# Sample stick-breaking attention: matmuls of four samples interleaved, four turned key tiles instead of two

## The chip, the cores and the metric

The kernel runs on one core of a Trainium2 chip. The metric is the device time of one whole execution in microseconds (us), lower is better; the kernel before took 3508.71 us, the median of three runs from 3504.46 to 3512.13.

## The reference

One step of a one-layer decoder trunk, float32, for a prompt (1024 rows) and 8 samples of 8 new rows, each sample with 4096 rows of past. Three branches read the normalised input: RWKV-7 mixing, stick-breaking attention, dilated window attention. They are gated and merged, and a convolutional feed-forward block follows. The change touches the stick-breaking attention of the samples alone (4 heads of 64, keys and values in pages of 128 rows that a page table names):

```
z = q.k / sqrt(64) + bias_h                      for every past and new key
log_keep = log_sigmoid(-z), 0 where the key is not before the query
att = exp(log_sigmoid(z) + sum of log_keep over the keys between)
out = att @ v
```

## The kernel before

`build` runs stages one after another, with a barrier between them; `stage_branch_b` calls `b_sample`, the stage of the change, about 1304 to 1673 us of the profile. Nothing of another stage overlaps with it.

The 8 samples form two groups (`grp`) of four (`i` = 0 to 3, `GB` = 4). The four samples of a group share the 128 partitions: sample i has rows 32i to 32i+31 (4 heads by 8 queries, `HQ` = 32). The 4096 past keys of a sample are 8 chunks (`c`, `NC` = 8) of 4 pages (512 keys, `CW`). Below, chunk n counts through both groups, 0 to 15. Each engine runs its own list in order; counters (`s[...]`) hold them together.

The score part, for each chunk:
- Keys are loaded into `kp`, one place per sample and page, so the pages of the next chunk may come only when the old ones are turned (`load_keys` waits on `tp`, counter of turned samples). SP's queue issues 9 of the 16 pages, ACT's queue 7: of sample 0 one, of samples 1, 2 and 3 two each (`ACT_KEYS`). Each issue reads the page number first (`value_load`, L1509).
- PE `turn` (L1572): eight 128x128 transposes of one sample's chunk into PSUM banks 0 to 3, two banks a sample. It waits for the pages and for `kt`, the copy of the sample two before.
- DVE copies the turned keys to `kT` (L1718), which before has two places (i % 2).
- PE `score` (L1581): two f32 matmuls of one sample, 128x32 weights from `qz`, 512 columns of `kT`, into the sample's 32 rows of PSUM bank 4. In the profile each f32 matmul is two records. The order is turn(c,0), score(c-1,3), turn(c,1), score(c,0), turn(c,2), score(c,1), turn(c,3), score(c,2).
- DVE `scores` (L1709, called L1720) evicts bank 4 for all four samples into `x`, after its copy of sample 0 of the next chunk.
- ACT runs, in a loop over c: the key loads of chunk c, then `soft_chunk(c-1)`: it waits for that chunk's `x` and makes three activations of it (L1643). DVE follows with `sp` (L1692).
At the end of a group DVE makes the running sum (L1727) and a subtraction (L1730) over 4160 columns, PE meanwhile gets no more copies. ACT takes the exponential (L1651).

The value part, per group: for each chunk PE transposes `x` (L1609), DVE copies it to `aT` (L1763, two places), and PE multiplies it with the value pages (L1622): four f32 matmuls a sample (one a page, 256 columns), accumulated in the sample's rows of one bank. A ninth, small piece uses the new rows (`kvt`). The pages stand in `vp`, again one place per sample and page. After its last page a sample counts up `pv` (L1626), and `load_values` of that sample's next chunk waits for just that count (L1525). SP issues 6 of a chunk's 16 value pages, ACT 6, POOL 4 (L1504).

Of the kernel before, what the change touches and what calls it, by code (L numbers as in the profile page):

```python
# [22 lines left out]
P = 128  # L23
# [421 lines left out]
def wait_apart(eng, sem, value, tick):  # L445


    eng.wait_ge(sem, value)
    eng.sem_inc(tick)
# [842 lines left out]
def stage_branch_b(g):  # L1292


    nc, a = g.nc, g.a
    w_in = a["w_in"][0].rearrange("(k p) f -> p k f", p=P)
    with ExitStack() as ctx:
        g.qb = ctx.enter_context(nc.sbuf_tensor("qb", [P, 6, T], F32))
        project(g, "bp", w_in[:, :, A_COLS:A_COLS + SB_COLS], 6, g.qb)
        g.kvt = ctx.enter_context(nc.sbuf_tensor("kvt", [P, SEQ // P + 1, 512], F32))  # L1300
        b_prompt(g)
        b_sample(g)
# [163 lines left out]
def b_sample(g):  # L1466
# [4 lines left out]
    nc, a, V_ = g.nc, g.a, g.nc.vector  # L1471
    NG, GB = 2, NB // 2
    HQ = SBH * NQ
    UP = 4
    NC, CW = NPAGE // UP, UP * P
    NK = PAST + TS
    with ExitStack() as ctx:
        sb = lambda name, shape, dt=F32: ctx.enter_context(nc.sbuf_tensor(f"bs_{name}", shape, dt))
        kp, vp = sb("kp", [P, GB, UP, 256]), sb("vp", [P, GB, UP, 256])
        kT = sb("kT", [P, 2, 2, CW])  # L1480
        pt = sb("pt", [1, NB * NPAGE], I32)
        qz = sb("qz", [P, 2, NB, HQ])
        x, l = sb("x", [P, NG, NK]), sb("l", [P, NG, NK])
# [15 lines left out]
        s = {n: g.sem(f"bs_{n}") for n in names}  # L1499
# [36 lines left out]
        with nc.Block() as block:  # L1536
            @block.sync
            def _(eng):
                eng.dma_start(pt[:, :], a["page_table"].rearrange("b n -> (b n)").rearrange("(a n) -> a n", a=1)).then_inc(s["pt"], 16)
                eng.dma_start(hide[:, :, :], a["c_new"]).then_inc(s["c"], 16)  # L1540
                eng.dma_start(hot[:, :], a["c_hot"]).then_inc(s["c"], 16)
                eng.wait_ge(s["pt"], 16)
                chunks(eng, lambda grp, c: load_keys(eng, "sync", grp, c, SYNC_KEYS))
                chunks(eng, lambda grp, c: load_values(eng, "sync", grp, c, SYNC_VALUES))
# [8 lines left out]
            @block.tensor  # L1553
            def _(eng):
                eng.wait_ge(s["q"], 4)

                for b in range(NB):
                    grp, i = b // GB, b % GB
                    for p in range(2):
                        mm = nc.tensor.matmul(g.ps[HQ * i:HQ * i + HQ, 5, grp * TS:(grp + 1) * TS], qz[:, p, b, :],  # L1560
                                              g.qb[:, 2 + p, SEQ:T], start=(p == 0), stop=(p == 1))
                mm.then_inc(s["zn"], 1)

                def turn(grp, c, i, new):

                    n = GB * (NC * grp + c) + i
                    wait_apart(eng, s_k[i], 16 * UP * (NC * grp + c + 1), s["pe"])
                    if not (new and i < 2):
                        wait_apart(eng, s["kt"], n - 1, s["pe"])
                    for p in range(2):  # L1570
                        for k in range(UP):
                            mm = nc.tensor.transpose(g.ps[:, 2 * (i % 2) + p, k * P:(k + 1) * P],  # L1572
                                                     kp[:, i, k, p * P:(p + 1) * P], g.ident)
                    mm.then_inc(s["tp"], 1)

                def score(grp, c, i, new):
                    wait_apart(eng, s["kt"], GB * (NC * grp + c) + i + 1, s["pe"])
                    if i == 0 and not new:
                        wait_apart(eng, s["x"], NC * grp + c + 1, s["pe"])
                    for p in range(2):  # L1580
                        mm = nc.tensor.matmul(g.ps[HQ * i:HQ * i + HQ, 4, :], qz[:, p, GB * grp + i, :],  # L1581
                                              kT[:, i % 2, p, :], start=(p == 0), stop=(p == 1))
                    mm.then_inc(s["z"], 1)

                def body(grp, c, leads):

                    new = grp == 0 and leads
                    for i in range(GB):
                        turn(grp, c, i, new)
                        if i:  # L1590
                            score(grp, c, i - 1, new)
                        elif not leads:
                            score(grp, c - 1, GB - 1, False)
                for grp in range(NG):
                    body(grp, 0, True)
                    with eng.Fori(1, NC) as c:
                        body(grp, c, False)
                    score(grp, NC - 1, GB - 1, False)

                for grp in range(NG):  # L1600
                    eng.wait_ge(s["am"], grp + 1)
                    for c in range(NC + 2):
                        if c <= NC:
                            n = c + (NC + 1) * grp
                            if n >= 2:
                                eng.wait_ge(s["ac"], n - 1)
                            for k in range(UP if c < NC else 1):
                                w = P if c < NC else TS
                                mm = nc.tensor.transpose(g.ps[0:w, 4 + n % 2, k * P:(k + 1) * P],  # L1609
                                                         x[:, grp, c * CW + k * P:c * CW + k * P + w], g.ident)  # L1610
                            mm.then_inc(s["at"], 1)
                        if c >= 1:
                            n = c - 1 + (NC + 1) * grp
                            eng.wait_ge(s["ac"], n + 1)
                            for i in range(GB):
                                if c <= NC:
                                    eng.wait_ge(s_v[i], 16 * (UP - 1) * (NC * grp + c))
                                    eng.wait_ge(s_vp[i], 16 * (NC * grp + c))
                                for k in range(UP if c <= NC else 1):
                                    rows = P if c <= NC else TS  # L1620
                                    rhs = vp[:, i, k, :] if c <= NC else g.kvt[0:TS, SEQ // P, 256:512]
                                    mm = nc.tensor.matmul(g.ps[HQ * i:HQ * i + HQ, 6 + grp, 0:256],  # L1622
                                                          aT[0:rows, n % 2, k * P + HQ * i:k * P + HQ * i + HQ], rhs,
                                                          start=(c == 1 and k == 0), stop=(c == NC + 1),
                                                          skip_group_check=True)
                                mm.then_inc(s["pv"], 1)  # L1626

                    eng.wait_ge(s["ot"], grp + 1)
                    for p in range(2):
                        mm = nc.tensor.transpose(g.ps[:, 2 * grp + p, 0:P], o[:, grp, p * P:(p + 1) * P], g.ident)  # L1630
                    mm.then_inc(s["o"], 1)
# [42 lines left out]
            def _(eng):  # L1674
# [30 lines left out]

                def scores(grp, c):

                    wait_apart(eng, s["z"], GB * (NC * grp + c + 1), s["dve"])
                    V_.tensor_scalar(x[:, grp, bass.ds(c * CW, CW)], g.ps[:, 4, :], HD ** -0.5, bias[:, :], ALU.mult,  # L1709
                                     ALU.add).then_inc(s["x"], 1)  # L1710

                def body(grp, c, leads):
                    for i in range(GB):
                        n = GB * (NC * grp + c) + i
                        wait_apart(eng, s["tp"], n + 1, s["dve"])
                        if not (grp == 0 and leads and i < 2):
                            wait_apart(eng, s["z"], n - 1, s["dve"])
                        V_.tensor_copy(kT[:, i % 2], g.ps[:, 2 * (i % 2):2 * (i % 2) + 2, :]).then_inc(s["kt"], 1)  # L1718
                        if i == 0 and not leads:
                            scores(grp, c - 1)  # L1720

# [18 lines left out]
                with eng.Fori(1, NC) as c:  # L1740
                    body(0, c, False)
                    sp_chunk(0, c - 1)
                scores(0, NC - 1)
                body(1, 0, True)
                sp_chunk(0, NC - 1)
                sums(0)
                with eng.Fori(1, NC) as c:
                    body(1, c, False)
                    sp_chunk(1, c - 1)
                scores(1, NC - 1)  # L1750
                hide_attention(0)
                sp_chunk(1, NC - 1)
                sums(1)
                for grp in range(NG):
                    for c in range(NC + 1):
                        n = c + (NC + 1) * grp
# [923 lines left out]
```

## Time and profile before

| | |
|---|---|
| median of three runs | 3508.71 us |
| profiled execution, first to last instruction | 3502.8 us |
| score part of `b_sample` | about 1312.7 to 1533 us |
| value part of `b_sample` | about 1533.7 to 1671.6 us |

The profiled execution's span is 5.91 us under the median of the runs, which also hold what lies around it. A timeline row has start, length, engine, line, operation, destination and source, a count of merged instructions and in brackets the idle time before. A matmul's length holds its way through the array, so back-to-back matmuls start closer than they last. PEclk is the granted share of TensorE's full 2.4 GHz; it is 1.00 or 0.50 (1.2 GHz) at a time.

### The profile page before, as it was taken

What the parts mean: (1) busy time and instruction counts of PE and PEld (TensorE: products, weight loads), DVE (VectorE), ACT (ScalarE), POOL (GpSimd) and SP (SyncE); (2) the same over time, 40 slices, a digit from 0 to 9 for tenths busy, and PEclk for the clock granted to TensorE, in tenths of its full rate; (3) what the DMA queues carried; (4) which work ended last, traced back from release to release, by engine and by line L of the source; (5) the groups of instructions that cost most, each with busy time, mean ns of one, the idle gap of its engine ahead of it and who ended that gap; (6) DMA issues with size and microseconds to landing.
All of it is one profiled execution on the core that took longest, in us unless ns stands there. A gap on an engine that the chain in (4) does not pass through costs nothing. (4 is left out here: it accounts for less than half of the span.)

```text
span 3502.8 us, 45032 instructions
## 1 busy us (share of the span) xinstructions
PE 2899.5 (83%) x16239; PEld 2422.7 (69%) x16239; DVE 1217.7 (35%) x1745; ACT 530.5 (15%) x958; POOL 550.5 (16%) x475
## 2 busy tenths in 40 slices
PE   4881889887838989877795979997949999999995
PEld 3881777876528334333684869996939999999994
DVE  3237421431241555630037011111135335254343
ACT  2012110110011551110012100010022102021012
POOL 1210100000001000012100011221123323233230
PEclk8895866876669899989897789998979999999997
DMA  3130700000022006557411241112101111111111
GB/s 112 43 128 0 265 1 1 0 0 16 4 98 64 12 21 183 153 164 237 150 48 53 109 140 45 45 38 77 36 18 42 40 46 45 45 42 40 45 33 59
DMA packets 248361, 236.44 MB, mean 67 GB/s; under 512 B 21784, under 2 KB 238593, under 8 KB 246418
## 3 DMA queue, kind: packets, MB, share of 16 engines
q1 hardware_dynamic: 196356, 167.98, 15.5%
q10 hardware_dynamic: 48816, 58.47, 5.1%
q0 software_dynamic: 3072, 8.39, 0.8%
q8 instruction: 77, 1.26, 0.2%
q14 instruction: 40, 0.33, 0.0%
HBM read 211.51 MB, written 45.11 MB: 73 GB/s over the span
## 5 line engine op out<-in xcount | busy, mean ns | idle before, releaser
L129 PE MATMUL ps<-ml,fu_wh 128*128 128x352 f32 (+1 forms) x1056 | 346.1, 328 | 46.8 <-POOL fu_wl L123 46.8
L131 PE MATMUL ps<-mh,fu_wl 128*128 128x352 f32 (+1 forms) x1056 | 345.7, 327 | 0.0
L130 PE MATMUL ps<-mh,fu_wh 128*128 128x352 f32 (+1 forms) x1056 | 345.5, 327 | 0.0
L123 POOL TENSOR_TENSOR fu_wl<-fu_wt,fu_wh 128x1024 fp32r<-128x1024 f32 (+2 forms) x76 | 179.1, 2357 | 378.2 <-DVE fu_wh L118 378.2
L129 PEld LDWEIGHTS ps<-ml,fu_wh 128*128 128x128 f32 x1056 | 199.2, 189 | 47.4 <-POOL fu_wl L123 47.4
L129 PE MATMUL ps<-mx_l,wgh 128*128 128x352 f32 (+1 forms) x576 | 195.9, 340 | 23.8 <-DMA mx_l<-scr_xl 23.8
L130 PEld LDWEIGHTS ps<-mh,fu_wh 128*128 128x128 f32 x1056 | 199.7, 189 | 0.0
L131 PEld LDWEIGHTS ps<-mh,fu_wl 128*128 128x128 f32 x1056 | 198.9, 188 | 0.0
L129 PE MATMUL ps<-al,fu_wh 128*128 128x384 f32 x528 | 176.3, 334 | 26.9 <-POOL al L123 26.9
L131 PE MATMUL ps<-mx_h,wgl 128*128 128x352 f32 (+1 forms) x576 | 189.3, 329 | 0.0
L130 PE MATMUL ps<-mx_h,wgh 128*128 128x352 f32 (+1 forms) x576 | 189.2, 328 | 0.0
L131 PE MATMUL ps<-ah,fu_wl 128*128 128x384 f32 x528 | 175.4, 332 | 0.0
L130 PE MATMUL ps<-ah,fu_wh 128*128 128x384 f32 x528 | 174.8, 331 | 0.0
L1622 PE MATMUL ps<-bs_vp,bs_aT 128*32 128x256 f32 x512 | 102.2, 399 | 40.6 <-DMA bs_vp<-in_cache_sb_v 19.5
L1581 PE MATMUL ps<-bs_kT,bs_qz 128*32 128x512 f32 x256 | 122.4, 602 | 14.4 <-DVE bs_x L1709 11.8
L129 PEld LDWEIGHTS ps<-mx_l,wgh 128*128 128x128 f32 x576 | 109.6, 190 | 27.3 <-issue 16.4
L2522 DVE TENSOR_SCALAR o<-o,cw,par 128x1104 f32<-128x1104 f32 x44 | 37.6, 855 | 258.9 <-ACT o L2495 176.3
L129 PEld LDWEIGHTS ps<-al,fu_wh 128*128 128x128 f32 x528 | 101.5, 192 | 28.0 <-POOL al L123 28.0
L2543 DVE TENSOR_TENSOR x<-x,ps 128x352 f32<-128x352 f32 (+3 forms) x96 | 45.4, 528 | 207.3 <-PE ps L131 207.3
L130 PEld LDWEIGHTS ps<-mx_h,wgh 128*128 128x128 f32 x576 | 109.9, 191 | 2.1
L1622 PEld LDWEIGHTS ps<-bs_vp,bs_aT 128*32 128x32 f32 x512 | 47.9, 114 | 90.8 <-DMA bs_vp<-in_cache_sb_v 21.8
L131 PEld LDWEIGHTS ps<-mx_h,wgl 128*128 128x128 f32 x576 | 109.2, 190 | 0.0
(435 smaller groups left out, 5804.0 us busy)
## 6 DMA issues: line engine op xcount, KB each, us to landing
fu_wt<-in_w_up SPq DMA_DIRECT2D x44, 512.0 KB, 3.8
bs_kp<-in_cache_sb_k SPq DMA_DIRECT2D x144, 128.0 KB, 2.4
out_win_sample<-in_cache_win SPq DMA_DIRECT2D x8, 2040.0 KB, 37.5
bs_kp<-in_cache_sb_k ACTq DMA_DIRECT2D x112, 128.0 KB, 2.7
bs_vp<-in_cache_sb_v SPq DMA_DIRECT2D x96, 128.0 KB, 3.4
bs_vp<-in_cache_sb_v ACTq DMA_DIRECT2D x96, 128.0 KB, 3.0
wgt<-in_w_in SPq DMA_DIRECT2D x24, 512.0 KB, 4.0
fu_wt<-in_w_down SPq DMA_DIRECT2D x24, 384.0 KB, 3.4
```

Of the source, the lines that this page charges most:

```text
L123: return eng.tensor_tensor(dst.bitcast(F32R), x, xh, ALU.subtract)
L129: nc.tensor.matmul(out, wh, xl, start=start, stop=False)
L130: nc.tensor.matmul(out, wh, xh, start=False, stop=False)
L131: return nc.tensor.matmul(out, wl, xh, start=False, stop=stop)
L1581: mm = nc.tensor.matmul(g.ps[HQ * i:HQ * i + HQ, 4, :], qz[:, p, GB * grp + i, :], kT[:, i % 2, p, :], start=(p == 0), stop=(p == 1))
L1622: mm = nc.tensor.matmul(g.ps[HQ * i:HQ * i + HQ, 6 + grp, 0:256], aT[0:rows, n % 2, k * P + HQ * i:k * P + HQ * i + HQ], rhs, start=(c == ...
L2522: V_.tensor_scalar(cv[:, h, 0:E], u[:, h, 0:E], col(g.cw[:, 0], h, j), col(g.cb, h, j), ALU.mult, ALU.add).then_inc(s["t0"], 1)
L2543: ins = V_.tensor_tensor(d, d, g.ps[:, 3 * h + c, 0:n], ALU.add)
```

## The change

`kT` has four places. All score matmuls of a chunk stand together (`scores`), p outside and sample inside, after the second turn of the next chunk; one count of `z` a chunk instead of four. DVE's copy of sample 0 waits for them. In the value part the page loop goes outside and the sample loop inside, so the waits for all four samples' pages come first and all four counts of `pv` come with the last page. The loads on SP, ACT and POOL are as before.

```diff
-        kT = sb("kT", [P, 2, 2, CW])
+        kT = sb("kT", [P, GB, 2, CW])
...
-                def score(grp, c, i, new):
-                    wait_apart(eng, s["kt"], GB * (NC * grp + c) + i + 1, s["pe"])
-                    if i == 0 and not new:
+                def scores(grp, c, new):
+                    wait_apart(eng, s["kt"], GB * (NC * grp + c + 1), s["pe"])
+                    if not new:
                         wait_apart(eng, s["x"], NC * grp + c + 1, s["pe"])
                     for p in range(2):
-                        mm = nc.tensor.matmul(g.ps[HQ * i:HQ * i + HQ, 4, :], qz[:, p, GB * grp + i, :],
-                                              kT[:, i % 2, p, :], start=(p == 0), stop=(p == 1))
+                        for i in range(GB):
+                            mm = nc.tensor.matmul(g.ps[HQ * i:HQ * i + HQ, 4, :], qz[:, p, GB * grp + i, :],
+                                                  kT[:, i, p, :], start=(p == 0), stop=(p == 1), skip_group_check=True)
                     mm.then_inc(s["z"], 1)
-                def body(grp, c, leads):
-                    new = grp == 0 and leads
+                def body(grp, c, leads, second=False):
                     for i in range(GB):
-                        turn(grp, c, i, new)
-                        if i:
-                            score(grp, c, i - 1, new)
-                        elif not leads:
-                            score(grp, c - 1, GB - 1, False)
+                        if i == 2 and not leads:
+                            scores(grp, c - 1, grp == 0 and second)
+                        turn(grp, c, i, grp == 0 and leads)
...
-                    score(grp, NC - 1, GB - 1, False)
+                    scores(grp, NC - 1, False)
...
-                                for k in range(UP if c <= NC else 1):
+                            last_k = (UP if c <= NC else 1) - 1
+                            for k in range(last_k + 1):
+                                for i in range(GB):
...
-                                mm.then_inc(s["pv"], 1)
+                                    if k == last_k:
+                                        mm.then_inc(s["pv"], 1)
...
-                        if not (grp == 0 and leads and i < 2):
-                            wait_apart(eng, s["z"], n - 1, s["dve"])
-                        V_.tensor_copy(kT[:, i % 2], g.ps[:, 2 * (i % 2):2 * (i % 2) + 2, :]).then_inc(s["kt"], 1)
+                        if i == 0 and not (grp == 0 and leads):
+                            wait_apart(eng, s["z"], NC * grp + c, s["dve"])
+                        V_.tensor_copy(kT[:, i], g.ps[:, 2 * (i % 2):2 * (i % 2) + 2, :]).then_inc(s["kt"], 1)
                         if i == 0 and not leads:
                             scores(grp, c - 1)
```

## Rows read from the trace of the kernel before

**Rows 1.** Page, part 1: busy time, share of the span, instructions.
```profile
PE 2899.5 (83%) x16239; PEld 2422.7 (69%) x16239; DVE 1217.7 (35%) x1745; ACT 530.5 (15%) x958; POOL 550.5 (16%) x475
```
**Rows 2.** Busy by stretch: length, PE, PEld, DVE, ACT, POOL, PEclk, DMA share, GB/s.
```profile
1328.30:1398.00 69.70, 68.87 (x289) 29.18 (x288) 37.49 (x36) 11.35 (x18) 0.00 (x0) 1.00 0.60 180
1433.20:1504.30 71.10, 70.25 (x288) 29.37 (x288) 37.38 (x36) 11.34 (x18) 0.00 (x0) 0.98 0.55 167
1542.00:1598.00 56.00, 47.79 (x245) 23.15 (x245) 3.88 (x7) 3.67 (x1) 13.57 (x26) 1.00 0.82 251
1616.00:1672.00 56.00, 44.49 (x245) 21.64 (x244) 4.02 (x7) 0.00 (x0) 12.87 (x24) 1.00 0.78 239
```
**Rows 3.** Timeline of one chunk of the score part, around one eviction of scores.
```profile
1348.61 1.90 PE L1581 MATMUL ps<-bs_kT,bs_qz 128*32 128x512 f32 x4
1350.45 1.09 PE L1572 MATMUL ps<-cf,bs_kp 128*128 128x128 f32 x8
1350.77 0.75 DVE L1709 TENSOR_SCALAR bs_x<-ps,bs_bias 128x512 f32 x1 [0.53 <-PE ps L1581]
1351.74 0.63 ACT L1643 ACTIVATE bs_l<-bs_x  x1 [9.48 <-PE ps L1572]
1351.80 1.23 DVE L1718 COPY bs_kT<-ps 128x1024 f32<-128x1024 f32 x1 [0.28 <-PE ps L1572]
1353.48 1.09 PE L1572 MATMUL ps<-cf,bs_kp 128*128 128x128 f32 x8
1354.50 1.05 PE L1581 MATMUL ps<-bs_kT,bs_qz 128*32 128x512 f32 x2
```
**Rows 4.** Timeline of ACT's queue, two windows that begin alike.
```profile
1355.12 2.79 ACTq L1511 DMA_DIRECT2D bs_kp<-in_cache_sb_k  x3
1355.12 7.64 ACTq L1511 DMA_DIRECT2D bs_kp<-in_cache_sb_k  x7
```
**Rows 5.** Timeline of SP's queue: key pages, then value pages.
```profile
1310.93 19.20 SPq L1511 DMA_DIRECT2D bs_kp<-in_cache_sb_k  x16
1351.54 10.18 SPq L1511 DMA_DIRECT2D bs_kp<-in_cache_sb_k  x9
1362.99 0.34 SPq L1511 DMA_DIRECT2D bs_kp<-in_cache_sb_k  x1
1491.36 10.33 SPq L1511 DMA_DIRECT2D bs_kp<-in_cache_sb_k  x9
1502.63 0.33 SPq L1511 DMA_DIRECT2D bs_vp<-in_cache_sb_v  x1
1538.26 5.34 SPq L1511 DMA_DIRECT2D bs_vp<-in_cache_sb_v  x5
1617.72 6.83 SPq L1511 DMA_DIRECT2D bs_vp<-in_cache_sb_v  x6
1624.22 2.08 SPq L1511 DMA_DIRECT2D bs_vp<-in_cache_sb_v  x2
```
**Rows 6.** DMA issues, median us to landing; last, L1511's of 1280 to 1720.
```profile
bs_kp<-in_cache_sb_k SPq DMA_DIRECT2D x63, 128.0 KB, 2.5
bs_kp<-in_cache_sb_k ACTq DMA_DIRECT2D x46, 128.0 KB, 2.8
bs_vp<-in_cache_sb_v SPq DMA_DIRECT2D x32, 128.0 KB, 3.4
...
DMA to landing us min/median/max: 1.9/2.9/4.2
```
**Rows 7.** Timeline: 32 score matmul records for the new keys, 8 samples.
```profile
1305.77 0.69 PE L1560 MATMUL ps<-qb,bs_qz 128*32 128x64 f32 x32 [2.63 <-DVE bs_qz L1679]
L1560 PE MATMUL ps<-qb,bs_qz x32: 219/219/243, 1305.8 to 1306.2; 128*32 128x64 f32 x32
```
**Rows 8.** Timeline of DVE at the evictions that open and close the loops.
```profile
1327.55 0.75 DVE L1709 TENSOR_SCALAR bs_x<-ps,bs_bias 128x512 f32 x1 [0.54 <-PE ps L1581]
1397.19 0.75 DVE L1709 TENSOR_SCALAR bs_x<-ps,bs_bias 128x512 f32 x1 [0.54 <-PE ps L1581]
1418.04 8.82 DVE L1727 TENSOR_TENSOR_SCAN bs_l<-cf,bs_l 128x4160 f32<-128x4160 f32 x1
1431.31 1.22 DVE L1718 COPY bs_kT<-ps 128x1024 f32<-128x1024 f32 x1
1432.44 0.74 DVE L1709 TENSOR_SCALAR bs_x<-ps,bs_bias 128x512 f32 x1
1503.53 0.75 DVE L1709 TENSOR_SCALAR bs_x<-ps,bs_bias 128x512 f32 x1 [0.55 <-PE ps L1581]
```
**Rows 9.** Timeline at a granted clock of 0.50: a turn, scores, values.
```profile
1315.01 1.86 PE L1572 MATMUL ps<-cf,bs_kp 128*128 128x128 f32 x8 [0.34 <-DMA bs_kp<-in_cache_sb_k]
1316.80 1.90 PE L1581 MATMUL ps<-bs_kT,bs_qz 128*32 128x512 f32 x4
1433.33 3.26 PE L1581 MATMUL ps<-bs_kT,bs_qz 128*32 128x512 f32 x4 [11.69 <-DVE bs_x L1709]
...
1534.16 0.18 PEld L1622 LDWEIGHTS ps<-bs_vp,bs_aT 128*32 128x32 f32 x1 [0.25 <-issue]
1534.58 0.18 PEld L1622 LDWEIGHTS ps<-bs_vp,bs_aT 128*32 128x32 f32 x1 [0.25 <-issue]
```
**Rows 10.** Value part: one chunk, DVE's copies, line L1622 with its waits.
```profile
1566.79 3.68 PE L1622 MATMUL ps<-bs_vp,bs_aT 128*32 128x256 f32 x16
1536.29 1.07 PE L1622 MATMUL ps<-bs_vp,bs_aT 128*32 128x256 f32 x4
1566.90 0.69 DVE L1763 COPY bs_aT<-ps 128x512 f32<-128x512 f32 x1 [7.45 <-PE ps L1609]
1582.41 0.69 DVE L1763 COPY bs_aT<-ps 128x512 f32<-128x512 f32 x1 [7.18 <-PE ps L1609]
L1622 PE MATMUL ps<-bs_vp,bs_aT x512: 376/379/636, 1533.7 to 1670.6; 128*32 128x256 f32 x171
L1622 PE MATMUL ps<-kvt,bs_aT x16: 375/388/400, 1598.3 to 1671.2; 64*32 64x256 f32 x16
```
**Rows 11.** Stretches in which the granted clock was 0.50, same columns as Rows 2.
```profile
1425.90:1436.00 10.10, 2.67 (x4) 0.54 (x4) 8.38 (x5) 1.89 (x3) 0.00 (x0) 0.50 0.10 28
1603.40:1610.20 6.80, 5.25 (x19) 2.79 (x20) 0.00 (x0) 0.00 (x0) 1.00 (x3) 0.50 0.73 228
```

More of the change, by code:

```diff
@@ L1574, in turn @@
                     mm.then_inc(s["tp"], 1)
-                def score(grp, c, i, new):
-                    wait_apart(eng, s["kt"], GB * (NC * grp + c) + i + 1, s["pe"])
-                    if i == 0 and not new:
+                def scores(grp, c, new):
+                    wait_apart(eng, s["kt"], GB * (NC * grp + c + 1), s["pe"])
+                    if not new:
                         wait_apart(eng, s["x"], NC * grp + c + 1, s["pe"])
                     for p in range(2):
-                        mm = nc.tensor.matmul(g.ps[HQ * i:HQ * i + HQ, 4, :], qz[:, p, GB * grp + i, :],
-                                              kT[:, i % 2, p, :], start=(p == 0), stop=(p == 1))
+                        for i in range(GB):
+                            mm = nc.tensor.matmul(g.ps[HQ * i:HQ * i + HQ, 4, :], qz[:, p, GB * grp + i, :],
+                                                  kT[:, i, p, :], start=(p == 0), stop=(p == 1), skip_group_check=True)
                     mm.then_inc(s["z"], 1)
-                def body(grp, c, leads):
-                    new = grp == 0 and leads
+                def body(grp, c, leads, second=False):
                     for i in range(GB):
-                        turn(grp, c, i, new)
-                        if i:
-                            score(grp, c, i - 1, new)
-                        elif not leads:
-                            score(grp, c - 1, GB - 1, False)
+                        if i == 2 and not leads:
+                            scores(grp, c - 1, grp == 0 and second)
+                        turn(grp, c, i, grp == 0 and leads)
                 for grp in range(NG):
                     body(grp, 0, True)
-                    with eng.Fori(1, NC) as c:
+                    if grp == 0:
+                        body(grp, 1, False, True)
+                    with eng.Fori(1 if grp else 2, NC) as c:
                         body(grp, c, False)
-                    score(grp, NC - 1, GB - 1, False)
+                    scores(grp, NC - 1, False)
                 for grp in range(NG):
@@ L1706, in scores @@
                 def scores(grp, c):
-                    wait_apart(eng, s["z"], GB * (NC * grp + c + 1), s["dve"])
+                    wait_apart(eng, s["z"], NC * grp + c + 1, s["dve"])
                     V_.tensor_scalar(x[:, grp, bass.ds(c * CW, CW)], g.ps[:, 4, :], HD ** -0.5, bias[:, :], ALU.mult,
```

## The prediction, made before the changed kernel ran

> **What bounds the kernel now.** I read the page first: PE is busy 83% of the span [rows 1], but that is a mean over stages with a barrier between them, so what counts is the stage of the change. The busy times by stretch then split it. In the score part PE is busy 68.87 of 69.70 us, in the value part 47.79 of 56.00, with the DMA engines at 0.82 [rows 2]. So the score part looks PE-bound and the change looks like a gain. The timelines of the queues say something else.
>
> Score part: evictions of scores end at 1328.30 and, six chunks later, at 1397.94, so a chunk takes 69.64 / 6 = 11.61 us; in the second group (1503.53+0.75-1433.18) / 6 = 11.85, its first being slow after the stall [rows 8]. PE's part is four times a turn and a score, 1350.45 to 1353.48 or some 2.9 us each, about 11.5 [rows 3]. But SP's queue needs 11.45 us a chunk for its nine issues (1351.54 to 1362.99), in the second group 11.27 from the last nine to the next [rows 5]: it has no slack to speak of. ACT takes 7.64 us for its seven, 3.60 between the end of an eviction (1351.52) and its next issue (1355.12), so some 11.3 [rows 3, 4]. Three engines stand within 3% of each other.
>
> Value part: a chunk takes 15.51 / 2 = 7.76 us from copy to copy in group 0 [rows 10], and the whole part 1533.7 to 1671.6, 137.9 us. SP's first issue of one chunk is at 1617.72, that of the next is the second of the row at 1624.22, so at 1624.22+2.08-0.34 = 1625.96: 8.24 us apart [rows 5]. The part is load-bound, and it reaches this rate only because the four samples are staggered: while PE multiplies sample 1, the pages of sample 0 are being fetched.
>
> **The change, part by part.**
>
> *Matmuls side by side.* Do four matmuls on different 32 columns of the array run at once? For the new keys 32 records of 64 columns take 0.69 us in all [rows 7]. A 512-column record starts 0.43 us after the one before, as four last 1.90 and two 1.05 [rows 3], so 64 columns are 0.053 us, and 32 in a row would take 1.7 us. Without the length of the last one, 0.22, the row leaves 0.47 [rows 7]: 3.6 at once. So I take the 16 score records as four steps, 1.90 us, the length of one sample's four [rows 3], instead of 7.3; the value records of a chunk as eight steps: 16 records last 3.68 us, 0.38 of it the last, so 0.22 a step, and eight are 7 x 0.22 + 0.38 = 1.9 us, instead of 6.9 [rows 10].
>
> The Trainium skill, "TensorEngine Tiling (Array Packing)", Theoretical Speedup, says that small weights of 32 columns or fewer can run up to four at a time; by it alone PE's score part would be some 5.4 us a chunk shorter and the kernel 16 x 5.4 = 86 us faster. Rows 7 agree with the rule. What it leaves out is who feeds PE.
>
> *Score part: a longer ring.* The scores of chunk c now stand behind the turn of sample 1 of chunk c+1, and they are one lump. Follow the eviction x(c-1). ACT waits for it, makes its activations, and only then issues its pages of chunk c+1: 3.60 us to the first issue [rows 3, 4]. PE needs sample 1's second page from this queue, the third issue: (2.79-0.34) = 2.45 later [rows 4]. Landing 2.8 [rows 6]. PE starts: between 0 and 0.3 (the longest gap from a matmul's end to DVE, 1350.51 to 1350.77, is 0.26 [rows 3]); I take 0.15. Turn to first score 1.02 (1353.48 to 1354.50). Scores 1.90, to DVE 0.26 [rows 3]. DVE now must copy sample 0 after the scores and before the eviction, since the copy waits for `z`: 1.13 from copy to eviction, then 0.75 [rows 8]. Sum: 3.60+2.45+2.8+0.15+1.02+1.90+0.26+1.13+0.75 = 14.06 us, and that is x(c). In the kernel before the same ring ran over sample 0 (no 2.45) and the copy stood beside the score (no 1.13): 10.5, hidden under 11.6. That cover is gone. Queued behind ACT's wait are its seven key loads, and PE waits for those. SP (11.45) is then idle part of the time.
>
> *The clock.* In 14.06 us PE has 4 turns and the scores, 6.0 us, with a pause of some 3.5 us between the turn of sample 3, over some 2.9 after the eviction, and sample 0's page at 3.60+2.8. After such thinning the granted clock fell to 0.50 at 1425.9 (busy 2.67 of 10.10 there) and at 1603.4 [rows 11]. At 0.50 a turn lasts 1.79 instead of 1.02 (1315.01 to 1316.80) and scores, partly in it, 3.26 instead of 1.90 [rows 9]. In the ring that is 14.06+0.77+1.36 = 16.2. I take 15.4, nearer to the slow end, since the pause falls just before the ring's turn.
>
> *Sum of the score part.* Twelve periods (x(0) to x(6), x(8) to x(14)): 12 x 15.4 = 184.8, before 69.64+71.10 = 140.7 [rows 8]: +44. The first eviction: SP's 14th page is issued about 1310.93 + 9 x 1.26 = 1322.3 [rows 5], +2.5+0.15+1.02+1.90+0.26+1.13+0.75 = 1330.0 instead of 1328.3: +1.7. Between the groups DVE's sum needs only the turns of the next chunk, not its scores: from x(6) 3.60, six more issues 6.5 to 7.3, landing 2.8, turn and copy 2.6, `sp` 0.7, so 16.5 instead of 20.1 (1397.94 to 1418.04 [rows 8]): -3.5. What follows x(14) (ACT's value loads, exponential, DVE's 13 us) stays. Total +42.
>
> *Value part: the stagger is lost.* All `pv` counts now come with the last page, and PE waits for all four samples before the first matmul; `vp` has one place. So load and multiply take turns. From the end of a matmul to SP's first issue 0.90 (1536.29+1.07 to 1538.26 [rows 5, 10]); to its sixth 6.83-0.33 = 6.50 [rows 5]; landing 3.4 with busy queues, 2.5 with less [rows 6], I take 3.0; start 0.15; the matmuls 1.9, and at a clock of 0.50, where steps are 0.43 apart [rows 9], 7 x 0.43 + 0.63 = 3.6. A period is 12.45 or 14.2 us instead of about 8. PE works 2 to 4 us in 12 to 14, so I take 13.9. ACT's six and POOL's four end before SP's. Transposes and `aT` copies lie under the loads. 15 periods (7 and 8) are 208.5, the first chunk 3.6, two pieces for the new keys 1.0 each: 214, before 137.9 [rows 10]: +76.
>
> The Trainium skill, "Trainium Kernel Development and Optimization", Best Practices, asks to double-buffer so that DMA and compute overlap. It speaks against this edit: one place per page was enough only while samples took turns. The trace agrees, in that PE worked 85% of the value part with single places [rows 2].
>
> The wider `kT` and the fewer counts cost nothing by themselves. Sum: +42+76 = +118 us on the profiled 3502.8, as on the median, which lies 5.9 above it: 3508.7+118 = 3627.
>
> **The rivals.**
> 1. *Both rings, but the rest of the stage hides one* (8%). If key pages came early enough, only the value part would pay: 3508.7+76 = 3585; if PE's queue still overlapped value chunks, only the score part: 3551. Against: single places in `kp` and `vp`.
> 2. *Faster: only queues bind* (5%). If ACT kept its lead of some 3 us because evictions came earlier than I have them (scores 5.4 us shorter), PE's saving would be cut off by SP's 11.45 instead of 11.61, and value chunks by 8.2. That would be 14 x 0.16 plus the first chunks of either part, 4 us each (6.9-1.9): -5 to -10, about 3501. It decides from the point where an eviction comes less than 11.45-3.6 = 7.8 us after ACT's first page is issued; my ring gives 10.5.
> 3. *PE's saving taken whole* (2%): the 5.4 us of each chunk, 7.3 less 1.9, and PE the only bound: 3508.7-86 = 3423. The Tiling page of the Trainium skill is on its side. SP's spacing forbids it.
> 4. *Not side by side with 512 and 256 columns* (5%). Then scores take 7.0 and values 7.0 in the rings: periods 19.2 and 17.6, +91-2 and 15 x 17.6+9-138 = +135: 3733. Rows 7 speak against it, with smaller shapes.
>
> **How the numbers follow.** Forecast 80%. Its own ends: landings of 1.9 (the shortest [rows 6]) and 2.5, clock full: 13.2 and 11.95 us, +17 and +45, so 3571; landings 0.6 longer and clock 0.50 throughout: 16.8 and 15.0, +60 and +93, so 3662. I give 3572 to 3665. No change can be told within 0.2% (7 us). Faster holds rivals 2 and 3 in most part, 6%; same 1%; slower 93%.
>
> **What would show it.** Evictions L1709 15 us apart and SP's key issues with waits; ACT's idle time before its activation short or none; L1581 records starting in fours; L1622 in bursts of 32 within 2 to 4 us, 13 to 14 us apart, each after a wait on DMA, with the granted clock near 0.50. Wrong it would be if evictions stay 11.5 us apart, if pages of the next value chunk are issued before the burst ends, or if the records don't overlap.

## The result, and the profile after

The changed kernel takes 3635.47 us (median; 3633.81 to 3636.75) against 3509.45 before (3504.46 to 3512.13; four runs, of which three gave the 3508.71 above): ratio 1.0361, 95% interval 1.0346 to 1.0375, 126 us slower. The profiled execution spans 3633.9 us, 131.1 more than before. From SP's first key page to the first value matmul it needs 274.9 us (before 227.2), from there to the last one 220.3 (before 137.5): 47.7 + 82.8 = 130.5 us, so the whole difference of the two profiled executions lies in the changed stage. (The medians differ by 5 us less, since the profiled execution before was 6.7 us under its median and this one 1.6.) Of the run before_places below, one execution of five took 3663.86 us, in a slower state of the chip; its ratio is of the other four.

The busy times by stretch, with the columns of [rows 2], two stretches of the score part and two of the value part:
```profile
1330.00:1422.20 92.20, 54.46 (x286) 32.64 (x283) 35.09 (x37) 11.35 (x18) 0.00 (x0) 0.70 0.47 139
1453.20:1548.40 95.20, 57.71 (x287) 34.57 (x286) 35.23 (x37) 11.35 (x18) 0.00 (x0) 0.65 0.46 134
1593.00:1667.00 74.00, 24.02 (x204) 12.27 (x208) 3.60 (x6) 3.67 (x1) 10.73 (x20) 0.59 0.47 142
1708.00:1780.00 72.00, 22.39 (x180) 11.08 (x180) 3.46 (x5) 0.00 (x0) 10.73 (x20) 0.57 0.49 146
```
PE went from 99% busy to 59% in the score part and from 85% to 32% in the value part, the granted clock from 1.00 to a mix of 0.50 and 1.00, the DMA share of the value part from 0.82 to 0.47. No engine is busy most of the time. This is what a ring of waits looks like: a circle of steps through several engines, each of which can start only when the one before it is done.

**The score ring.** Rows from the timeline of one chunk after (L1713 is the eviction, L1722 the copy of turned keys, L1583 the scores, L1647 ACT's activations):
```profile
1344.33 0.74 DVE L1713 TENSOR_SCALAR bs_x<-ps,bs_bias 128x512 f32 x1
1345.29 0.63 ACT L1647 ACTIVATE bs_l<-bs_x  x1 [12.94 <-DVE bs_x L1713]
1348.67 7.55 ACTq L1511 DMA_DIRECT2D bs_kp<-in_cache_sb_k  x7
1351.08 1.94 PE L1572 MATMUL ps<-cf,bs_kp 128*128 128x128 f32 x8 [3.67 <-DMA bs_kp<-in_cache_sb_k]
1353.58 1.94 PE L1572 MATMUL ps<-cf,bs_kp 128*128 128x128 f32 x8 [0.56 <-DMA bs_kp<-in_cache_sb_k]
1355.45 0.20 PEld L1583 LDWEIGHTS ps<-bs_kT,bs_qz 128*32 128x32 f32 x8 [0.33 <-issue]
1355.45 3.64 PE L1583 MATMUL ps<-bs_kT,bs_qz 128*32 128x512 f32 x16
1356.31 0.20 PEld L1583 LDWEIGHTS ps<-bs_kT,bs_qz 128*32 128x32 f32 x4 [0.66 <-issue]
1357.16 0.20 PEld L1583 LDWEIGHTS ps<-bs_kT,bs_qz 128*32 128x32 f32 x4 [0.66 <-issue]
1359.27 1.22 DVE L1722 COPY bs_kT<-ps 128x1024 f32<-128x1024 f32 x1 [9.89 <-PE ps L1583]
1360.41 0.74 DVE L1713 TENSOR_SCALAR bs_x<-ps,bs_bias 128x512 f32 x1
```
Read it as a circle: eviction ends 1345.07, ACT's first page 3.60 later, turn of sample 1 at 1353.58 (4.91 later, held by a DMA), scores 1.87 later, 3.64 long, copy 0.18 after them, eviction 1.14 later and 0.74 long: 16.08 us, from end to end of the evictions. Every step either waits for the one before it or stands behind it in its engine's own list. Over the six periods of the first group the same steps last 3.60, 4.90 (2.41 to the third issue, 2.20 landing, 0.29 to PE's start), 1.87, 3.05, 1.33 (hop and copy) and 0.74 us on average, together 15.48; the scores alone differ much, 2.07 to 3.64 us by the clock, and in this chunk they take the longest. The weight loads show the four column groups: four loads every 0.85 us, all 16 records in 3.64.

**The value ring**, rows from the timeline of one chunk (L1625 the value matmuls, L1610 transposes; the view ends within the last row's burst):
```profile
1593.26 3.64 PE L1625 MATMUL ps<-bs_vp,bs_aT 128*32 128x256 f32 x32 [10.01 <-DMA bs_vp<-in_cache_sb_v]
1596.83 1.12 PE L1610 MATMUL ps<-cf,bs_x 128*128 128x128 f32 x4
1597.75 6.69 SPq L1511 DMA_DIRECT2D bs_vp<-in_cache_sb_v  x6
1597.79 6.48 ACTq L1511 DMA_DIRECT2D bs_vp<-in_cache_sb_v  x6
1607.45 1.46 PE L1625 MATMUL ps<-bs_vp,bs_aT 128*32 128x256 f32 x9 [9.51 <-DMA bs_vp<-in_cache_sb_v]
```
Matmuls end 1596.90, SP's first page 0.85 later, its sixth 6.36 after that, PE starts 3.34 after the sixth, 3.64 of matmuls: 14.19 us. Over the seven periods of the first group the three steps behind a burst last 0.85 to 0.89, 6.34 to 6.36 and 3.31 to 3.99 us. In [rows 10] the same work took 7.8 us, with PE and queues working at once.

### The profile page after: what moved, and what is told of

It is laid out like the page before. It is cut to its first block and busy times, and to the rows that moved or that the text cites. A ratio compares the mean times of both kernels' runs of the same rounds, so it can differ in the third digit from the quotient of the medians.

```text
span 3633.9 us, 44889 instructions
## 1 busy us (share of the span) xinstructions
PE 2823.6 (78%) x16239; PEld 2416.1 (66%) x16239; DVE 1213.6 (33%) x1745; ACT 530.7 (15%) x958; POOL 550.5 (15%) x475
## 3 DMA queue, kind: packets, MB, share of 16 engines
q1 hardware_dynamic: 196356, 167.98, 14.9%
## 5 line engine op out<-in xcount | busy, mean ns | idle before, releaser
L1625 PE MATMUL ps<-bs_vp,bs_aT 128*32 128x256 f32 x512 | 57.4, 626 | 163.0 <-DMA bs_vp<-in_cache_sb_v 148.4
L1572 PE MATMUL ps<-cf,bs_kp 128*128 128x128 f32 x512 | 99.5, 361 | 100.0 <-DMA bs_kp<-in_cache_sb_k 64.5
L1572 PEld LDWEIGHTS ps<-cf,bs_kp 128*128 128x128 f32 x512 | 80.9, 188 | 133.3 <-issue 133.2
L1625 PEld LDWEIGHTS ps<-bs_vp,bs_aT 128*32 128x32 f32 x512 | 25.3, 168 | 187.1 <-issue 172.1
L1722 DVE COPY bs_kT<-ps 128x1024 f32<-128x1024 f32 x64 | 76.9, 1219 | 137.9 <-PE ps L1583 118.7
```

What stands on the lines that cost most here:

```text
L1722: V_.tensor_copy(kT[:, i], g.ps[:, 2 * (i % 2):2 * (i % 2) + 2, :]).then_inc(s["kt"], 1)
```

## The experiments

Evictions are given as the mean distance, in us, of the first seven evictions of the chunk loop, the parts as above; both are from the profiled execution. The kernel before, run beside each of them, took 3505.7 to 3509.3 us. One profile is a rough measure of the score part: the change, scores_only, warm_values and value_places have the same one, and it took 274.9, 272.5, 267.9 and 279.0 us.

| run | us | ratio to before (95%) | evictions | score part | value part |
|---|---|---|---|---|---|
| before (profile) | 3509.45 | 1 | 11.61 | 227.2 | 137.5 |
| the change | 3635.47 | 1.0361 (1.0346, 1.0375) | 15.48 | 274.9 | 220.3 |
| scores_only | 3548.22 | 1.0127 (1.0108, 1.0145) | 15.61 | 272.5 | 137.4 |
| values_only | 3588.16 | 1.0240 (1.0221, 1.0259) | 11.61 | 230.3 | 220.3 |
| scores_first | 3586.33 | 1.0228 (1.0207, 1.0248) | 11.70 | 224.2 | 219.0 |
| scores_after_one | 3608.64 | 1.0291 (1.0274, 1.0308) | 13.61 | 244.4 | 220.8 |
| warm_values | 3614.56 | 1.0308 (1.0288, 1.0327) | 14.81 | 267.9 | 207.1 |
| sample_outside | 3641.17 | 1.0383 (1.0365, 1.0400) | 15.10 | 271.7 | 228.3 |
| value_places | 3531.67 | 1.0065 (1.0047, 1.0082) | 15.92 | 279.0 | 112.8 |
| both_mended | 3484.21 | 0.9929 (0.9912, 0.9947) | 12.18 | 227.6 | 111.7 |
| before_places | 3478.50 | 0.9914 (0.9899, 0.9929) | 11.61 | 227.2 | 105.9 |
| pool_keys | 3461.23 | 0.9871 (0.9856, 0.9887) | 10.96 | 205.8 | 114.6 |
| best | 3456.71 | 0.9853 (0.9836, 0.9869) | 11.01 | 208.8 | 105.7 |
| pool_keys_not_interleaved | 3475.76 | 0.9902 (0.9885, 0.9918) | 11.61 | 227.0 | 105.4 |

**scores_only, values_only.** Each has one half of the change's diff.

> The score matmuls interleaved and four kT places as in the change, the value part as before. Two rings (my theory): the score part alone pays, evictions of scores about 15.4 us apart, value chunks about 8 us; time near 3509 + 47 = 3556 us. Rival, that the interleaving of matmuls costs only in the value part (one place of vp) and the score part is as fast as before: 3509 us or a little less. Rival, the clock: with the value part dense again its granted clock is 1.00 there, and the score part keeps stretches of 0.50.

> The value matmuls interleaved, with all waits first and all counts last, the score part as before. Two rings: value chunks 14.4 us apart, evictions of scores 11.6 us; time near 3509 + 81 = 3590 us, and the two gains over before of this and the run with the scores alone add up to the change's 126 us. If the parts hide one another, the sum of the two is larger or smaller than 126 by more than 10 us.

+42 and +82 us over the kernel before beside them (forecast 47 and 81), together 123.5 of the change's 126: the two rings are separate and add up. The first rival (score part free) falls. Busy times of scores_only, same columns, score part and value part:
```profile
1330.00:1421.20 91.20, 55.13 (x278) 32.96 (x276) 33.37 (x35) 10.09 (x16) 0.00 (x0) 0.66 0.46 138
1583.00:1640.00 57.00, 47.37 (x253) 23.12 (x253) 4.21 (x8) 3.67 (x1) 13.45 (x25) 1.00 0.80 246
```
The clock of 0.66 belongs to the score ring alone; with the value order of before that part is back at 1.00 and 137.4 us.

**scores_first, scores_after_one.** Only the place of the lump moves:
```diff
-                        if i == 2 and not leads:
+                        if i == 0 and not leads:   # scores_first; i == 1 in scores_after_one
                             scores(grp, c - 1, grp == 0 and second)
```


> The change, but PE makes the scores of chunk c-1 before the turn of sample 0 of chunk c instead of after that of sample 1. The ring over ACT's key pages is then two chunks long. Two rings: evictions fall from 15.4 to 11.5 to 12 us apart (SP's nine issues bind), ACT waits less, time near 3635 - 45 = 3590 us. Rival, that DVE's copy behind the scores or the low clock makes the 15.4: the copy still stands behind the scores, evictions stay above 14 us, time above 3620 us.

> The change, but the scores of chunk c-1 stand after the turn of sample 0 of chunk c (not after that of sample 1). The ring over ACT then needs only ACT's first page, 2.45 us earlier. Two rings: evictions 15.4 - 2.45, less what the clock gives back, so 12.3 to 13 us apart; 12 periods give 29 to 37 us, time near 3602 us. Rival, that any place of the lump gives the same period (DVE's copy and the clock bind): 15 us and 3635 us.

Measured 3586.33 and 3608.64 us, where 3590 and 3602 were expected. The period goes 15.48, 13.61, 11.70 as the lump moves ahead of one turn and of both. This is the test of the score ring: DVE's copy stands behind the scores in all three, and still the loss goes (the score part even takes 224.2 us, 3 less than before). What ties is which of ACT's pages the scores wait for. Moving past one turn gave 1.87 of the 2.45 us expected from the two issues, so the period missed its forecast of 12.3 to 13. The ring of scores_after_one, from an eviction that ends at 1336.77:
```profile
1340.38 7.53 ACTq L1511 DMA_DIRECT2D bs_kp<-in_cache_sb_k  x7
1342.78 1.94 PE L1572 MATMUL ps<-cf,bs_kp 128*128 128x128 f32 x8 [3.67 <-DMA bs_kp<-in_cache_sb_k]
1344.65 3.41 PE L1583 MATMUL ps<-bs_kT,bs_qz 128*32 128x512 f32 x16
1348.25 1.23 DVE L1722 COPY bs_kT<-ps 128x1024 f32<-128x1024 f32 x1 [7.16 <-PE ps L1583]
1349.39 0.74 DVE L1713 TENSOR_SCALAR bs_x<-ps,bs_bias 128x512 f32 x1
```
Over its six periods the steps are those of the change without the 2.41 us of issues, but the landing is 0.15 longer (2.35 instead of 2.20), PE's start 0.15 (0.44 instead of 0.29) and the scores 0.22 (3.27 instead of 3.05, the clock being at 0.50 for the most part of all six): that is where the rest went. Busy times, scores_first and then scores_after_one:
```profile
1327.80:1398.00 70.20, 44.04 (x286) 26.59 (x285) 36.28 (x37) 11.33 (x18) 0.00 (x0) 0.85 0.59 175
```
```profile
1322.50:1404.20 81.70, 50.53 (x288) 29.07 (x288) 35.92 (x38) 11.35 (x18) 0.00 (x0) 0.75 0.56 161
```
In scores_first PE has 44 us of work in 70, where before it had 69, and the chunk is as long: the bound is now SP's nine issues. SP's queue from 1329 to 1399 in the change and in scores_first:
```profile
1329.44 68.74 SPq L1511 DMA_DIRECT2D bs_kp<-in_cache_sb_k  x42
1329.47 69.14 SPq L1511 DMA_DIRECT2D bs_kp<-in_cache_sb_k  x55
```
In scores_first SP's first pages stand 11.46 to 11.48 us apart, chunk after chunk, with the same 1.61 to 1.64 us between the last page of one and the first of the next: it never waits. In the change it issues 42 pages in the time of 55.

**warm_values.** Idle transposes while PE waits for values:
```diff
+                            if c <= NC and NC * grp + c > 1:
+                                if grp and c == 1:
+                                    eng.wait_ge(s["ob"], 4)
+                                for k in range(72):
+                                    nc.tensor.transpose(g.ps[:, 3 - 2 * grp, 0:P], g.ident, g.ident)
```


> The change, and while PE waits for the value pages it makes 72 idle transposes of the identity into an unused bank (nothing of the result reads them). Two rings: the matmuls of a chunk shrink from 3.6 to 1.9 us since the granted clock stays at 1.00, the load half of the ring (about 10.7 us) stays: value chunks 14.4 to about 12.7 us apart, time near 3635 - 25 = 3610 us. Rival, that the low clock is the cause of the value part's loss: 83 us come back, time near 3555 us.

3614.56, some 21 us back (by the ratios 1.0361 and 1.0308, 18 to 19), value part 207.1, 13 less than in the change. The score part, which the edit leaves alone, came out 7 us shorter in this profile, within what it differs anyhow. Busy times of two stretches of it, and one burst:
```profile
1585.00:1650.00 65.00, 54.75 (x540) 47.94 (x530) 3.60 (x6) 3.67 (x1) 10.76 (x20) 0.95 0.54 162
1700.00:1760.00 60.00, 48.49 (x467) 42.08 (x465) 2.77 (x4) 0.00 (x0) 9.15 (x18) 0.94 0.53 164
```
```profile
1584.64 1.93 PE L1631 MATMUL ps<-bs_vp,bs_aT 128*32 128x256 f32 x32 [1.56 <-DMA bs_vp<-in_cache_sb_v]
```
The clock is at 0.95 in these stretches, yet only half of the bursts ran at full speed throughout. A chunk with such a burst takes 12.5 to 13.0 us, the others 14.2 to 14.9. What came back is 13 us; had every burst been fast, some 1.8 us a chunk, about 27 of the value part's 83 us, would have (an estimate from these distances). The rest is the load half of the ring, unchanged at 6.35 to 6.37 us from the first page to the sixth and 3.3 to 3.8 from there to PE's start. So the low clock adds to the loss but isn't its cause.

**sample_outside.** In both lumps the sample loop stands outside:
```diff
-                            for k in range(last_k + 1):
-                                for i in range(GB):
+                            for i in range(GB):
+                                for k in range(last_k + 1):
```


> The change with its waits, counts and places, but within each lump the samples stand outside again (all matmuls of sample 0, then of sample 1, and so on). If the loss comes from the waits and counts alone, as my rings say, the order of the matmuls changes only the length of a burst: value bursts 3.6 to about 6 or 7 us (PE looks only a few matmuls ahead), value chunks 17 us apart or a little less as the clock may rise, score lumps of four a sample stay near their length; time 3660 to 3685 us. Rival, that interleaving itself costs: time falls below 3635 us.

A miss (3660 to 3685 were expected): 3641.17, only 6 us more, though value bursts grew from 3.0 to 5.7 to 7.0 us (first to last start) as expected. The value chunks stayed at 14.4, but for the one between the groups. I had overlooked that with the sample outside a sample's last page comes early, and so does its count. Its timeline, the view beginning within the burst, which starts at 1590.52:
```profile
1591.78 5.13 PE L1625 MATMUL ps<-bs_vp,bs_aT 128*32 128x256 f32 x29
1595.02 4.19 SPq L1511 DMA_DIRECT2D bs_vp<-in_cache_sb_v  x4
```
SP fetches the next chunk's first page at 1595.02, while PE is still multiplying until 1596.91. That is 4.50 us after the burst's first matmul, and in the change it is 4.49: what the burst got longer by is hidden, the issues and the landing aren't. So half a stagger (counts, not waits) gives nothing back, and neither does undoing the order of the matmuls: with the waits in front, the loss stays. The 6 us more are hardly clear, the intervals of the two ratios overlap.

The run shows one thing more. A score lump of it, so in sample order, and for comparison a value burst of the run before_places below, also in sample order:
```profile
1355.62 1.94 PE L1583 MATMUL ps<-bs_kT,bs_qz 128*32 128x512 f32 x16
1537.80 4.59 PE L1628 MATMUL ps<-bs_kp,bs_aT 128*32 128x256 f32 x32
```
The 16 score records, four a sample, take 1.94 us, as short as interleaved: the four samples run side by side because their matmuls stand together, whatever their order. With eight records a sample, one after another, 32 would take 7.2 us at 0.22 a step; they take 4.59 when all pages have landed, against 1.93 interleaved. So the order before already had part of the gain in the value part.

**value_places, both_mended, before_places.** Value pages of odd chunks go where the keys stood:
```diff
+        place = (vp, kp)
...
+                if m == 1:
+                    wait_apart(eng, s["tp"], GB * (2 * NC - 1) + i + 1, s[tick])
+                elif m > 1:
+                    wait_apart(eng, s["pv"], GB * (m - 2 + (m - 2 >= NC)) + i + 1, s[tick])
+                load_unit(eng, grp, c, i, place[m % 2], "cache_sb_v", (s_vp if tick == "pool" else s_v)[m % 2], pages[i])
```
(m is the chunk through both groups; the loads' loops are written out.)

> The change, but value pages of odd chunks go to the place of the keys, which is free in the value part, with counts of their own, so a chunk's pages are fetched while the chunk before is multiplied. The loops of value loads are written out. Two rings: the value ring is gone, the queues' issues (six of SP, 1.2 us each) bind: chunks 14.4 to about 7.8 us apart, value part 221 to about 125 us, time near 3635 - 95 = 3540 us. Rival, that the DMA engines can't go faster with bursts of loads or that the cold clock binds: chunks stay above 11 us, time above 3585 us.

> The change with the scores before the turn of sample 0 and with two places for value pages. Two rings: both rings are gone, what is left are the queues: score chunks 11.6 us, value chunks 7.8 us, time near 3495 to 3505 us, within 15 us of the kernel before although PE needs 5 us less a chunk in both parts. Rival: PE's saving shows once the rings are gone, chunks of 9 us and 7 us, time near 3460 us.

> The kernel before with two places for value pages (odd chunks in the keys' place) and written-out value loads, no interleaving. If SP's issues bind the value part before (8.0 us a chunk), only little comes: value chunks 7.6 us, 3500 us. If the ring through one place bound it too, or if the loops' issues are what is slow, chunks come near 7 us and 3490 us. Against both_mended (3484 us) it shows what the interleaved matmuls are worth once the rings are gone.

With two places the interleaved value part falls from 220.3 to 112.8 us, well below the 125 expected, and with the scores first as well the kernel is 0.7% faster than before, 3484.21 us, which is better than the 3495 to 3505 expected. But before_places, with nothing interleaved, is at least as fast, 3478.50 (3490 to 3500 expected): two places and written-out loads help the kernel before by 31 us, and there the value part is 105.9, shorter than the 111.7 of the interleaved one. Busy times of before_places, and last those of both_mended:
```profile
1535.00:1590.00 55.00, 52.24 (x318) 26.95 (x315) 7.04 (x15) 3.67 (x1) 18.21 (x34) 1.00 0.94 301
1595.00:1630.00 35.00, 33.39 (x181) 16.75 (x180) 3.46 (x5) 0.00 (x0) 10.21 (x19) 1.00 0.97 310
```
```profile
1540.00:1590.00 50.00, 25.41 (x229) 12.67 (x226) 4.46 (x9) 3.67 (x1) 15.07 (x29) 0.65 0.91 288
```
The DMA engines are now at 0.94 to 0.97, with 301 to 310 GB/s instead of 251. PE is at 95% too, but in both_mended it is at 51% and the part is no shorter, so the DMA engines are the likelier bound; no run moves them alone. I had put the value part before down to SP's issue rate; that was not the whole of it.

**pool_keys, best, pool_keys_not_interleaved.**
```diff
-        SYNC_KEYS, ACT_KEYS = ((0, 1, 2), (0, 1), (0, 1), (0, 1)), ((3,), (2, 3), (2, 3), (2, 3))
+        SYNC_KEYS, ACT_KEYS = ((0, 1), (0, 1), (0, 1), (0,)), ((2,), (2,), (2,), (1, 2))
+        POOL_KEYS = ((3,),) * 4
...
+                chunks(eng, lambda grp, c: load_keys(eng, "pool", grp, c, POOL_KEYS))
```


> As both_mended, and POOL's queue takes one of the four key pages of each sample (SP 7, ACT 5, POOL 4 issues a chunk). If SP's nine issues (11.5 us) bind the score chunks of both_mended, chunks fall to 9.5 to 10.5 us, where PE's and DVE's own ring (turns, four copies of 1.13, scores, about 9.5 us) or ACT stands: 14 x 1.5 = 20 us less, about 3463 us. Rival, that DVE or ACT bind already at 11.5 us: same as both_mended, 3484 us.

> As pool_keys, but the value matmuls stand sample by sample with each sample's waits and count, as in the kernel before, on the two places for value pages. The stagger lets loads and matmuls mix finely: the value part falls from 114.6 us (pool_keys) to about 106 us (as in before_places), the score part stays at 206 us: 3453 us. Rival, that with two places the order no longer matters: 3461 us.

> The kernel before with the two places and POOL's key pages, nothing interleaved. With SP relieved PE's own 2.86 us a sample binds: evictions stay 11.5 to 11.6 us apart, score part 226 us, time as before_places, 3478 us. The difference to the run best, about 20 to 25 us, is what side-by-side score matmuls are worth once their feed allows it. Rival, that SP bound the score part before: evictions fall below 11 us here too, and the difference is under 10 us.

pool_keys is 23 us faster than both_mended, its evictions 10.96 us apart (9.5 to 10.5 expected). ACT has two pages fewer there as well, so the run alone doesn't say which queue bound; but in both_mended SP's first pages are 11.45 to 11.47 us apart for six chunks without a wait, so it was SP's issues. best, with the value matmuls back in sample order on two places, is the fastest, 3456.71 us, 1.5% under the kernel before; its distance to pool_keys, 4.5 us, is within the spread of the two, the value part's 105.7 instead of 114.6 is in the profiles (the run lies between its forecast of 3453 and its rival's 3461). Without interleaved scores the same loads give 3475.76, as expected. Busy times of the score part, best and then pool_keys_not_interleaved:
```profile
1330.00:1383.60 53.60, 31.39 (x242) 20.65 (x240) 29.88 (x32) 9.47 (x15) 10.76 (x21) 0.98 0.66 196
```
```profile
1340.20:1398.30 58.10, 57.45 (x243) 24.38 (x241) 31.29 (x31) 9.45 (x15) 10.73 (x20) 1.00 0.62 180
```
PE is at 99% without and at 59% with interleaving. So the score half of the change is worth 19 us (18.2 in the profiled score parts), where 20 to 25 were expected, but only where the queues and the order of waits let PE use it. The value half is worth nothing in any run: on two places the part takes 111.7 to 114.6 us interleaved and 105.4 to 105.9 in sample order.

## Why the prediction was right

Forecast 3627 us, slower, 3572 to 3665; measured 3635.47. Both rings are there, step by step as forecast. That the total came so close is in part luck, since some terms were off in opposite ways.
- *Matmuls side by side*: right, four at once with 512 and 256 columns too (four loads every 0.85 us above; at full clock the 32 value records start within 1.6 us in warm_values, 7 steps of 0.22). Rival 4 is out. (Its sum has a slip: 12 x 19.2 less 140.7 is 90, not 91. At the slow end of the range the value period by its own terms is 14.8, not 15.0, which would lower that end by 4 us.)
- *The ring over ACT's pages*: right in every step and its rivals tested by moving the lump. Terms forecast and measured, the mean of six periods: 3.60 and 3.60; issues, landing and start 5.40 and 4.90; turn 1.02 to 1.79 and 1.87; scores 1.90 to 3.26 and 3.05 (2.07 to 3.64); hop and copy 1.39 and 1.33; eviction 0.75 and 0.74. The landing was 0.6 us shorter than its row of before; against that the clock cost 2.0 us a period, where the forecast of 15.4 has 1.34 for it. The two nearly cancel, which is the luck in 15.4 and 15.48. A lump that is cold throughout lasts 3.64, more than the row at 1433.33 [rows 9], which ran partly at full clock. In the second group the period is 15.98. The score part came to +48 instead of +42: the twelve periods gave +48.0 (forecast +44), the first eviction +4.6 (+1.7), its turn and scores being at half clock, and the stretch between the groups -4.9 (-3.5).
- *The value ring*: right; the step mis-sized is the landing, 3.0+0.15 where PE started 3.31 to 3.99 after the last issue, 3.58 on average, and a little the clock, which was 0.50 in nearly every burst rather than in most: 14.4 instead of 13.9, +83 instead of +76. The terms 0.90+6.50 were 0.85+6.36.
- *Double buffers*, the rule of the Trainium skill, "Trainium Kernel Development and Optimization", Best Practices (double-buffer, so that DMA and compute overlap), was the right one to weigh. value_places shows it: a second place, with loads that are written out (below), took 107.5 us off the changed value part.
- *Rival 1* is out by scores_only and values_only, *rivals 2 and 3* by the result.
- One sign I gave was wrong: ACT's idle time before its activation was not short. Its own round is 11.3 us, the ring 15.5, so ACT waits too, some 4 us a chunk. The 12.94 of the row above also hold its own issues, which the profile counts as idle time: the last one ended at 1341.2, and from there to 1345.29 it waited. The waits of the score part:
```profile
ACT bs_l L1647 <- DVE bs_x L1713: 84.7, 6, 18.2
DVE bs_kT L1722 <- PE ps L1583: 54.4, 6, 9.9
```
In a ring every member waits for the one before it; no engine is late by itself.

## What to carry to other kernels

Before packing small matmuls together, draw the circle that each buffer makes (load, use, count, next load): with a single place per buffer, waiting for all and releasing all turns an overlap into a sum, and PE's saving of 5 us a chunk came with chunks that are 4 to 6 us longer. Look at the issuing queues beside the engine that is 99% busy: two queues within 3% of it leave nothing to win there. Packing the scores paid 19 us once keys came from a third queue as well and the lump stood ahead of the turns. Packing the values never paid; the second place did, with either order. And matmuls for different columns of the array need only stand together to run side by side: with four records a sample the order among them made no difference.

## What the runs showed that I had not expected

- Written-out loads are issued faster than looped ones. In the value part of the kernel before SP's pages start 1.33 us apart (median), in before_places 1.16; ACT's 1.27 and 1.12. That isn't waiting for PE: in the change, where all four counts of a chunk come at once, SP's are 1.33 apart too, and POOL's 1.39 against 1.24 in value_places. Two edits stand in these kernels, the places and the written-out loops, and no run parts them; that the loops are the cause is likely, not shown.
- More pages in flight land later each but faster in sum: value pages took 3.4 us (SP), 3.1 (ACT) and 3.6 (POOL), medians, from issue to landing before (SP's in [rows 6]), at 239 to 251 GB/s; those of before_places, all queues, at 301 to 310 GB/s:
```profile
DMA to landing us min/median/max: 2.5/3.9/6.0
```
